# Feature takes with 512-column products over both row parts, and a sum of halves at the evacuation

### What does this kernel compute?

```python
def first_block(x, ...):                       # block 1, one layer
    h = rms_norm(x, norm_mix_g[l])
    (f_q, f_k, ..., n_g, g_a, g_b) = split_cols(h @ w_in[l])   # g_a, g_b: 256 x 1024 each
    ...
    mix = jax.nn.sigmoid(g_a) * out_a + jax.nn.sigmoid(g_b) * out_b
    x = x + mix @ w_out[l]

# block 2, each of two layers; z = rms_norm_2(x, g) @ w_in_2[l] is split into
# q, f, i, z of the HGRN2 half and q, k, v, z of the attention half
qf = jax.nn.silu(q)                            # q, f_logit: 256 x 1024, wanted with features on partitions
logf = jnp.logaddexp(jnp.log(lb), jnp.log1p(-lb) + jax.nn.log_sigmoid(f_logit))
# sliding-window attention's output is multiplied by silu(z) of its half
```

### Which lines change?

Per slice of inputs the product of the high weights with the high rows and the one with the low rows become one product of 512 columns: its moving side is `op_both[:, :, k, :]`, a view of `op_rows` with the 256 high and the 256 low columns of slice k, and it fills a whole bank. The product of low weights with high rows is added to the bank's first half. Each take has a bank to itself now, where two takes shared one. At the end of each take `halves_out` on VectorE adds the two halves of the bank with a reduction over a strided view, and writes the 256 columns to their place; the ScalarE copies of 512 columns per two takes are gone. The counts that others wait for change with it.

```diff
--- before.py
+++ after.py
@@ -81,7 +81,7 @@
 
 L_QA, L_KV, L_ZA, L_QF, L_IH, L_ZH, L_ATT, L_HG = 0, 8, 10, 18, 34, 42, 50, 58
 
-OUT_L1, OUT_L2, TOK_L1, TOK_L2 = 14, 13, 6, 7
+OUT_L1, OUT_L2, TOK_L1, TOK_L2 = 18, 19, 6, 7
 
 FOX_JOBS, L1_JOBS = 4, 12
 
@@ -449,10 +449,6 @@
             return 3 if n == 1 else 7
 
 
-        def feature_at(t0, t):
-            return (t - t0) // 2 % 2, (t - t0) % 2
-
-
         place_r = [384]
 
         def small(n):
@@ -613,15 +609,15 @@
                     if h == 0:
                         m.then_inc(tail_mm, 1)
 
-            def feature_take(t, b, f, n, uses):
+            def feature_take(t, b, n, uses):
                 w = weights_of(t)
-                if f == 0:
-                    pe.wait_ge(out_free[b], uses)
+                pe.wait_ge(out_free[b], uses)
                 for k in range(KT):
                     rows_ready(n, k, 1)
                     c = k % 4 * P
-                    m = mm3(ps[:, b, f * S:(f + 1) * S], tuple(x[:, c:c + P] for x in w[k // 4]),
-                            (hi3[:, k, :], lo3[:, k, :]), k == 0, k == KT - 1)
+                    w_k = tuple(x[:, c:c + P] for x in w[k // 4])
+                    T.matmul(ps[:, b, :], w_k[0], op_both[:, :, k, :], start=k == 0, stop=False)
+                    m = T.matmul(ps[:, b, 0:S], w_k[1], hi3[:, k, :], start=False, stop=k == KT - 1)
                 m.then_inc(taken, 1)
 
             def pair_turns(c, b, src3):
@@ -787,7 +783,7 @@
             def up_take(t, which, i):
                 w = weights_of(t)
                 b = i % 2
-                pe.wait_ge(out_free[b], 10 + 2 * which + i // 2)
+                pe.wait_ge(out_free[b], 14 + 2 * which + i // 2)
                 for f in range(2):
                     for k in range(4):
                         if which:
@@ -1068,8 +1064,7 @@
                 token_take(t, step, PIECE if i != 2 else Z5, 1, 0, i)
                 behind(t)
             for t in range(T_GATE, T_UP):
-                b, f = feature_at(T_GATE, t)
-                feature_take(t, b, f, 0, 6 + (t - T_GATE) // 4)
+                feature_take(t, (t - T_GATE) % 2, 0, 6 + (t - T_GATE) // 2)
                 behind(t)
             for t in range(T_UP, T_OUT):
                 which, i = divmod(t - T_UP, 4)
@@ -1106,10 +1101,9 @@
                     elif r < L_ZA:
                         token_take(t, r - L_KV, 256, 2, 2 + l, uses + 2)
                     elif r < L_IH:
-                        b, f = feature_at(t0 + L_ZA, t)
-                        feature_take(t, b, f, 2 + l, uses + 3 + (r - L_ZA) // 4)
+                        feature_take(t, (r - L_ZA) % 2, 2 + l, uses + 3 + (r - L_ZA) // 2)
                     else:
-                        token_take(t, (r - L_IH) % 4, PIECE, 1, 2 + l, uses + 9 + (r - L_IH) // 4)
+                        token_take(t, (r - L_IH) % 4, PIECE, 1, 2 + l, uses + 15 + (r - L_IH) // 4)
                     behind(t)
                 pe.wait_ge(value_out, L1_JOBS + SWA_PAIRS * (l + 1))
                 for t in range(t0 + L_ATT, t0 + L2_TAKES - 4):
@@ -1139,6 +1133,10 @@
 
             def settle():
                 dve.wait_ge(dv.sem, dv.n)
+
+            def halves_out(t, o, b):
+                dve.wait_ge(taken, t + 1)
+                V.tensor_reduce(o, ps[:, b, :].rearrange("p (y t) -> p t y", y=2), AX, ALU.add).then_inc(out_free[b], 1)
 
             def norm_sum(a):
                 dve.wait_ge(norm_sq, a + 1)
@@ -1852,6 +1850,7 @@
                 behind(t)
             for t in range(T_GATE, T_UP):
                 ahead(t)
+                halves_out(t, gates[:, (t - T_GATE) * S:(t - T_GATE + 1) * S], (t - T_GATE) % 2)
                 behind(t)
             for t in range(T_UP, T_OUT):
                 which, i = divmod(t - T_UP, 4)
@@ -1865,7 +1864,7 @@
                 dve.wait_ge(taken, t + 1)
                 tt(g[which], ps[:, b, :], g[which], ALU.mult).then_inc(out_free[b], 1)
                 if which:
-                    dve.wait_ge(out_free[b], 13 + i // 2)
+                    dve.wait_ge(out_free[b], 17 + i // 2)
                     tt(g[0], g[0], g[1], ALU.add).then_inc(mix, 1)
                     for n in ((i,) if i < 2 else (2, 3) if i == 3 else ()):
                         dve.wait_ge(mix_hi, n + 1)
@@ -1901,6 +1900,13 @@
                         dve.wait_ge(tok_mm, tok + 1)
                         V.tensor_copy(zb3[:, 0, ZQA:ZQA + 512], ps[:, 0, :]).then_inc(out_free[0], 1)
                     ahead(t)
+                    if L_ZA <= r < L_QF:
+                        dve.wait_ge(swa_T, 5 * l + 4)
+                        halves_out(t, za[:, (r - L_ZA) * S:(r - L_ZA + 1) * S], r % 2)
+                    elif L_QF <= r < L_IH:
+                        j, n = divmod(r - L_QF, 8)
+                        c = (4 * j + n % 4) * S
+                        halves_out(t, (Q if n < 4 else K)[:, c:c + S], r % 2)
                     if r == 4:
                         V.memset(buf_c[:, :], 0.0).then_inc(am_zero, 1)
                     behind(t)
@@ -1993,21 +1999,21 @@
 
             def gates_on(n):
                 for b in range(2):
-                    act.wait_ge(out_free[b], 8 + 2 * n)
+                    act.wait_ge(out_free[b], 10 + 4 * n)
                 g = gates[:, n * 2048:(n + 1) * 2048]
                 A.activation(g, g, ACT.Sigmoid).then_inc(gate_on, 1)
 
             def silu_za(arg):
                 l, i = arg
                 for b in range(2):
-                    act.wait_ge(out_free[b], OUT_L1 + OUT_L2 * l + 4 + i)
+                    act.wait_ge(out_free[b], OUT_L1 + OUT_L2 * l + 5 + 2 * i)
                 o = za[:, i * 1024:(i + 1) * 1024]
                 A.activation(o, o, ACT.Silu).then_inc(za_on, 1)
 
             def qf_on(arg):
                 l, j = arg
                 for b in range(2):
-                    act.wait_ge(out_free[b], OUT_L1 + OUT_L2 * l + 7 + 2 * j)
+                    act.wait_ge(out_free[b], OUT_L1 + OUT_L2 * l + 11 + 4 * j)
                 c = slice(j * 1024, (j + 1) * 1024)
                 A.activation(FG[:, c], K[:, c], ACT.Sigmoid).then_inc(qf_sig, 1)
                 A.activation(K[:, c], K[:, c], ACT.Sigmoid, scale=-1.0).then_inc(qf_sig, 1)
@@ -2228,12 +2234,6 @@
                 behind(t)
             for t in range(T_GATE, T_UP):
                 ahead(t)
-                n = (t - T_GATE) // 4
-                b, f = feature_at(T_GATE, t)
-                if f:
-                    c = (4 * n + 2 * b) * S
-                    act.wait_ge(taken, t + 1)
-                    copy(gates[:, c:c + 512], ps[:, b, :]).then_inc(out_free[b], 1)
                 behind(t)
             for t in range(T_UP, T_OUT):
                 which, i = divmod(t - T_UP, 4)
@@ -2284,17 +2284,6 @@
                             copy(zb3[:, 0, c:c + n], ps[:, 0, 0:n]).then_inc(out_free[0], 1)
                         act.wait_ge(taken, t + 1)
                         copy(zb3[:, 1, c:c + n], ps[:, 1, 0:n]).then_inc(out_free[1], 1)
-                    elif L_ZA <= r < L_QF and (r - L_ZA) % 2:
-                        n = (r - L_ZA) // 2
-                        act.wait_ge(swa_T, 5 * l + 4)
-                        act.wait_ge(taken, t + 1)
-                        copy(za[:, n * 512:(n + 1) * 512], ps[:, n % 2, :]).then_inc(out_free[n % 2], 1)
-                    elif L_QF <= r < L_IH and (r - L_QF) % 2:
-                        j, n = divmod(r - L_QF, 8)
-                        b = n // 2 % 2
-                        c = (4 * j + 2 * b) * S
-                        act.wait_ge(taken, t + 1)
-                        copy((Q if n < 4 else K)[:, c:c + 512], ps[:, b, :]).then_inc(out_free[b], 1)
                     elif r in (45, 49):
                         c, n = (ZZ, 6) if r == 45 else (ZZ + 512, 7)
                         act.wait_ge(tok_mm, tok + n)
```

### What does the profiler show before the change?

The page is one execution under the profiler, slowest core; times in us unless marked ns, Lnnn a source line. Parts: engine busy times, 40 slices in busy tenths (PEclk is TensorE's granted clock), DMA queues, the critical chain, the costliest instruction groups (busy, mean ns, idle before and its releaser), DMA issues.

```text
span 1050.7 us, 16466 instructions
## 1 busy us (share of the span) xinstructions
PE 1012.0 (96%) x6087; PEld 865.6 (82%) x6087; DVE 845.8 (80%) x1665; ACT 657.3 (63%) x1323; POOL 49.0 (5%) x48
## 2 busy tenths in 40 slices
PE   5999999999999999999999999999998999999997
PEld 4877878887888878888879899889876988888886
DVE  5879867768999999999979776896758877598684
ACT  6465555647888798888854776733445567753252
POOL 0201100002011010010000000000100000000010
PEclk9999999999999999999999999999999999999999
DMA  8542353333999999999954333333345434233321
GB/s 341 201 160 83 120 214 147 132 149 130 382 391 354 363 360 383 381 361 372 371 197 176 142 121 121 121 121 120 141 160 181 161 125 156 91 147 125 116 85 41
DMA packets 30177, 211.30 MB, mean 201 GB/s; under 512 B 3728, under 2 KB 3856, under 8 KB 5136
## 3 DMA queue, kind: packets, MB, share of 16 engines
q1 hardware_dynamic: 28368, 205.01, 52.2%
q10 hardware_dynamic: 1728, 5.21, 1.4%
HBM read 209.16 MB, written 1.05 MB: 200 GB/s over the span
## 4 chain that ended last, share of the span: by engine, by line
PE 68%; DVE 17%; ACT 7%; DMA 4%; issue 2%; POOL 0%; ACTq 0%; DVEq 0%; POOLq 0%; SPq 0%
PE ps L530 18%; PE ps L532 17%; PE ps L531 17%; DVE w_lo L410 8%; PE ps L1008 5%; PE ps L535 4%; DMA ring<-in_panels 4%; ACT w_hi L1937 2%; PE ps L692 2%; PE ps L722 1%; ACT s_buf L1983 1%; DVE s_buf L413 1%; DMA g_in<-in_prm 1%; PE ps L1000 1%; PE ps L746 1%
## 5 line engine op out<-in xcount | busy, mean ns | idle before, releaser
L410 DVE TENSOR_TENSOR w_lo<-ring,w_hi 128x512 fp32r<-128x512 f32 x760 | 481.6, 691 | 84.4 <-ACT w_hi L1937 83.7
L1937 ACT ACTIVATE w_hi<-ring 128x512 fp32r<-128x512 f32 x760 | 424.6, 620 | 162.2 <-PE ps L532 122.7
L530 PE MATMUL ps<-w_hi,op_rows 128*128 128x512 f32 (+2 forms) x800 | 315.2, 394 | 7.7 <-DVE op_rows L410 3.1
L532 PE MATMUL ps<-w_hi,op_rows 128*128 128x512 f32 (+2 forms) x800 | 308.4, 385 | 0.0
L531 PE MATMUL ps<-w_lo,op_rows 128*128 128x512 f32 (+2 forms) x800 | 307.6, 384 | 0.0
L530 PEld LDWEIGHTS ps<-w_hi,op_rows 128*128 128x128 f32 x800 | 151.0, 189 | 41.1 <-DVE w_lo L410 5.5
L532 PEld LDWEIGHTS ps<-w_hi,op_rows 128*128 128x128 f32 x800 | 150.8, 189 | 31.0
L531 PEld LDWEIGHTS ps<-w_lo,op_rows 128*128 128x128 f32 x800 | 151.2, 189 | 27.5
L530 PE MATMUL ps<-op_rows,w_hi 128*128 128x256 f32 x544 | 157.4, 289 | 0.0
L531 PE MATMUL ps<-op_rows,w_hi 128*128 128x256 f32 x544 | 153.8, 283 | 0.0
L532 PE MATMUL ps<-op_rows,w_lo 128*128 128x256 f32 x544 | 153.7, 283 | 0.0
(11 more groups left out here) (247 smaller groups left out, 1059.3 us busy)
## 6 DMA issues: line engine op xcount, KB each, us to landing
ring<-in_panels SPq DMA_DIRECT2D x194, 1024.0 KB, 5.9
cst<-in_c ACTq DMA_DIRECT2D x1, 1229.0 KB, 7.3
buf_a<-in_pre ACTq DMA_DIRECT2D x2, 512.0 KB, 6.4
keys<-in_post ACTq DMA_DIRECT2D x2, 512.0 KB, 5.0
out<-x_tok SPq DMA_DIRECT2D x2, 512.0 KB, 2.6
cst<-in_c ACTq DMA_DIRECT2D x1, 960.0 KB, 6.6
x_tok<-in_x SPq DMA_DIRECT2D x1, 512.0 KB, 4.9
x_tok<-in_x ACTq DMA_DIRECT2D x1, 512.0 KB, 5.1
```

What stands on the lines that cost most here:

```text
L410: return V.tensor_tensor(o, a, b, op)
L530: T.matmul(o, l[0], r[0], start=start, stop=False)
L532: return T.matmul(o, l[1], r[0], start=False, stop=stop)
L1937: return A.activation(o, a, ACT.Copy, scale=scale)
```

### How fast was the old version?

| what | value |
|---|---|
| median of 3 runs | 1052.88 us (1050.92 to 1057.92) |
| profiled execution | 1052.49 us, span 1050.7 us |
| PE busy | 1012.0 us, 96% |
| PEld (weight loads) busy | 865.6 us, 82% |
| DVE (VectorE) busy | 845.8 us, 80% |
| ACT (ScalarE) busy | 657.3 us, 63% |
| chain that ended last | PE 68%, DVE 17%, ACT 7%, DMA 4%, issue 2% |
| DMA | 211.30 MB, mean 201 GB/s |
| granted TensorE clock | 0.999 |

### Faster or slower?

Run time went up by 0.66%.

The changed kernel takes 1060.13 us (median of 4 runs, 1059.88 to 1061.09) against 1052.1 us of the kernel before (4 runs): the ratio is 1.0066, with a 95% interval of 1.0037 to 1.0095. It is slower, by 8 us by these medians (7 us by the ratio); the forecast was 1 us faster. The experiments further down are compared with 25 runs of the kernel before, whose median is 1053.06 us (1049.98 to 1056.24); against that the change costs 7.1 us.

What follows compares the result with a forecast made beforehand. The prediction saw TensorE fed without pause for long stretches, with attention jobs looping through VectorE and ScalarE between takes. It summed -3.5 us (layers) and +2.5 us (gates) to -1 us: 1052 us, range 1045 to 1061 us.

Steps and rivals of the forecast that it cites:

- the sum fits before a job's weighing: Layers: 0.7 us of slack before a job's turn and 0.50 us of VectorE idle barely hold the 0.69 us sum.
- 3.5 us of gain: Layers: of 5.1 us gained by the takes, 3.5 us stands; the rest goes into jobs without slack.
- strong rival: Jobs near the takes: all 24 weighings late, TensorE waits about 0.45 us each, some 11 us, about 1062 us; no separate chance.
- The takes' gain: All 64 feature takes: each falls from 2.88 to 2.77 us, 0.11 us less, 6.8 us in all.
- The gate stage: Gates, VectorE 11.47 of 12 us busy: 1.7 us gain lost, 3 to 4 us new stalls on top; entered as +2.5.

### Why was the prediction wrong?

**The main cause.** In each of the two layers, VectorE adds the halves of the last feature take only after eight `qf_bound` operations and the low parts of two pieces of weights that stand before the sum in its program. The take ended at 661.4 us and the sum began at 664.82. TensorE needs that bank for the token take that follows, and idled 2.55 us instead of 0.82 (2.58 us in layer 1). After the gap its clock was granted at 0.50, the lower of its two levels (1.2 GHz): six products came 0.43 us apart instead of 0.23, and the 16 side products behind them took 2.44 us instead of 2.02. The Trainium skill, "TensorE: Matmul & The Clock Gate", Part 1 (the HAM clock gate), gives 426.7 ns from start to start for 512 columns at the lower level; the trace agrees, with 0.43 us. From the end of the gap to the start of the next token take 4.78 us passed, and not 3.75. The stages behind the feature takes grew by 2.6 and 2.5 us. With the sum moved ahead of the `qf_bound` work and of the two pieces, and nothing else changed, the kernel took 1055.3 us against 1060.1 us: 4.9 us back, of the 7.1 us by which the changed kernel lies above the median of 25 runs of the kernel before, 1053.1 us. Before the change ScalarE emptied this bank, behind four high parts of pieces: it began at 660.90, and TensorE waited 0.82 us.

**The step that failed.** The prediction followed the sums where attention jobs run, and asked whether the sum fits before a job's weighing. In the layers it mostly does: the sum of 0.68 us lay in the idle time before the weighing, and TensorE's gap from take to take is 2.67 us in both traces at five places of each layer. Two turns of each layer waited longer, by 0.9 us together in layer 0 and 1.0 us in layer 1. The stages with the layers' feature takes came out at +0.8 and -0.1 us, and the stages behind them at +2.6 and +2.5: 5.8 us lost, where the forecast's sum let 3.5 us of gain stand. It never looked at the last take of a layer, whose bank is wanted by another kind of take while VectorE does other work first. Its own strong rival (each of the 24 jobs near these takes weighed late, some 11 us, so about 1062 us) came near the measured time for another reason. The turns' waits for their weighings grew by 3.9 us in all, and moving only the last sum of each layer took away most of the loss. The rival's price doesn't add up as written either: 11 us on top of the kernel before are 1064 us, and 1057 us with the forecast gain.

**The takes' gain was sized too large.** The forecast took 0.11 us a take, 6.8 us in all, from rows in which the 512-column product takes token weights as its moving side. In the new takes the long product holds TensorE for 0.235 us and not 0.227, so the pair costs 0.351 us where three short ones took 0.360. The takes gained 3.9 us in all. In the kernel before, 256 columns took 0.120 us and 512 took 0.227, so 256 more columns cost 0.107 us and some 13 ns are left as the fixed part of a product. The Trainium skill, "TensorE: Matmul & The Clock Gate", Part 1 (the HAM clock gate), has a fixed cost of about 2.5 ns per product at the higher level. An estimate by that page's figure would be 64 x 8 x 2.5 ns = 1.3 us of gain; the measured 3.9 us decide.

**And only a part of that gain reached the end.** With ScalarE copying the high half instead of the sum (the low-row product computed but left out of the result), the kernel took 1052.1 us, 1 us less than the one before by the medians and not clear of noise, though its takes were 3.6 us shorter. In its gate stage the takes gave 1.0 us and the gaps between them took 1.0 us back; 0.8 us of that are turns that waited longer for their weighing. With the sums in place and the 512-column product split again into two of 256, the three stages with feature takes were 2.4 us longer than in the changed kernel. But behind them TensorE's clock did not fall, and the stages there were 1.4 us shorter in each layer; that kernel took 1061.2 us, 1.1 us more than the changed one.

**The gate stage was right in kind, and nearly in size.** The forecast told of the 1.7 us of gain lost and 3 to 4 us of stalls on top, but its sum has +2.5 us. By its words it should be 3.5 us, or some 2 us with the gain taken off the stalls. The trace has +1.9 us. VectorE was busy for 11.79 of 12 us, and the turns on TensorE waited 4.5 us for their weighings in this stage instead of 2.5. With the gate stage put back as well as the last sum moved, the kernel took 1052.3 us, 0.9988 of the kernel before (0.9972 to 1.0003).

**What stays open.** Why the long product takes 0.235 us here and 0.227 us in the token takes was not tested; it is no effect of the sums, since the takes are nearly as long with ScalarE copies in place of the sums (the 24 takes of layer 0: 65.94 us against 65.82). And the clock fell after a gap of 2.55 us, but not after one of 2.43 us with the 512-column product split into two of 256, where the products behind the gap came 0.24 us apart; what tells the two apart was not tried. Last, 1055.3 us with only the last sums moved and 1052.3 us with the gate stage put back too differ by more than the 1.6 to 1.9 us that the traces have for that stage.

### What carries over to other kernels?

When an evacuation moves to an engine that works in program order, look at each place where the bank goes to a different kind of work, the last of a series above all: the steady state can have room for it while the last one stands behind a long block and holds up TensorE. Merging products saves only the short ones' overhead, here 0.06 us in a take of 2.9 us, and that is soon spent if each take costs another engine 0.68 us in a loop. Before a gain on TensorE is counted, look whether it waits in that stage for others already.

### What did the runs show of the hardware?

- Two fp32r products that share their weights and go as one of 512 columns save little: with the third product 0.351 us (0.235 + 0.116) against 0.360 us (3 x 0.120).
- A gap of 2.55 us on TensorE was followed by a stretch at the lower clock (products 0.43 us apart, granted clock 0.50 from 666 to 669 us). Against the kernel with short products it cost 1.6 us on top of the gap: six products took 2.58 us and not 1.51, and the 16 side products 2.44 us and not 1.95. In that kernel a gap of 2.43 us was followed by no such stretch.
- A VectorE sum of the two halves of a PSUM bank with a strided view (512 to 256 elements a partition) takes 0.68 us, the same as a plain reduction of 512 elements in SBUF, 0.69 us.
